# Two pooled gate tiles move from the projection into the first stage, and the rotary key tile is summed on VectorE

**Profiler page.** How to read it: one execution, slowest core, us unless ns; L and a number is a source line. 1 busy time by engine, 2 the same in 40 slices (tenths; PEclk the granted TensorE clock), 3 DMA queues, 4 the chain that set the end, 5 groups by cost and what they waited for, 6 DMA issues and landing times.

```text
span 904.9 us, 12260 instructions
## 1 busy us (share of the span) xinstructions
PE 886.4 (98%) x4754; PEld 739.5 (82%) x4754; DVE 700.5 (77%) x857; ACT 426.2 (47%) x633; POOL 204.1 (23%) x169
## 2 busy tenths in 40 slices
PE   9999999999999999999999999999999999999995
PEld 6776788888888888888888788989898978788884
DVE  5555898789997699957887385778777779988795
ACT  4655567535334444333333342645454547445444
POOL 1322200310003100001004753010002015393741
PEclk9999999999999999999999999999999999999998
DMA  9999933235462454388874663648448135685844
GB/s 358 417 419 422 414 133 111 85 114 209 137 173 99 117 163 177 127 278 312 301 295 157 163 189 114 212 126 186 163 106 187 47 140 223 242 233 189 246 170 185
DMA packets 36885, 184.08 MB, mean 203 GB/s; under 512 B 4411, under 2 KB 5819, under 8 KB 26716
## 3 DMA queue, kind: packets, MB, share of 16 engines
q1 hardware_dynamic: 32384, 146.99, 43.6%
q0 software_dynamic: 3968, 35.65, 16.2%
q10 hardware_dynamic: 476, 0.66, 0.2%
HBM read 177.39 MB, written 37.75 MB: 238 GB/s over the span
## 4 chain that ended last, share of the span: by engine, by line
PE 86%; DVE 5%; DMA 5%; ACT 3%; issue 1%; SPq 0%; POOL 0%; ACTq 0%; DVEq 0%
PE pp L2331 40%; PE pp L2361 17%; PE pp L2641 14%; PE pp L2246 4%; DMA ada_raw<-in_w_ada_dram 3%; PE pp L2222 3%; PE pp L2607 2%; DVE wo_lo L1896 1%; DVE side_lo L1892 1%; PE pp L2252 1%; DMA w_raw<-in_wb_dram 1%; PE pp L2599 1%; PE pp L2598 1%; DVE softmax_stats L1858 1%; ACT U L1144 1%
## 5 line engine op out<-in xcount | busy, mean ns | idle before, releaser
L2331 PE MATMUL pp<-h_hi,w_hi 128*128 128x512 f32 x544 | 213.4, 392 | 1.0 <-ACT U L988 1.0
L2331 PE MATMUL pp<-h_hi,w_lo 128*128 128x512 f32 x544 | 212.1, 390 | 0.0
L2331 PE MATMUL pp<-h_lo,w_hi 128*128 128x512 f32 x544 | 212.0, 390 | 0.0
L1573 DVE TENSOR_TENSOR w_lo<-w_raw,w_hi 128x1024 fp32r<-128x1024 f32 x68 | 91.4, 1344 | 63.9 <-ACT w_hi L935 63.1
L935 ACT ACTIVATE w_hi<-w_raw 128x1024 fp32r<-128x1024 f32 x68 | 71.8, 1056 | 134.6 <-PE pp L2331 114.5
L2331 PEld LDWEIGHTS pp<-h_hi,w_hi 128*128 128x128 f32 x544 | 102.3, 188 | 22.6 <-issue 1.4
L2331 PEld LDWEIGHTS pp<-h_hi,w_lo 128*128 128x128 f32 x544 | 102.2, 188 | 21.6
L2331 PEld LDWEIGHTS pp<-h_lo,w_hi 128*128 128x128 f32 x544 | 102.3, 188 | 20.4
L1896 DVE TENSOR_TENSOR wo_lo<-wo_raw,wo_hi 128x2048 fp32r<-128x2048 f32 x28 | 82.3, 2949 | 11.8 <-ACT wo_hi L1189 11.8
L2641 PE MATMUL pp<-wo_hi,side_hi 128*128 128x512 f32 x224 | 87.4, 390 | 1.4 <-DVE wo_lo L1896 1.4
L2641 PE MATMUL pp<-wo_hi,side_lo 128*128 128x512 f32 x224 | 87.3, 390 | 0.0
(11 more groups left out here) (367 smaller groups left out, 1931.9 us busy)
## 6 DMA issues: line engine op xcount, KB each, us to landing
w_raw<-in_wb_dram SPq DMA_DIRECT2D x68, 512.0 KB, 3.7
ada_raw<-in_w_ada_dram SPq DMA_DIRECT2D x15, 2048.0 KB, 13.2
w_out_sums<-in_w_out_dram POOLq DMA_DIRECT2D x16, 1024.0 KB, 9.2
w_gate_raw<-in_w_gate_dram SPq DMA_DIRECT2D x16, 1024.0 KB, 7.2
wo_raw<-w_out_sums SPq DMA_DIRECT2D x16, 1024.0 KB, 4.9
wo_raw<-in_w_out_dram SPq DMA_DIRECT2D x12, 1024.0 KB, 4.8
wa_raw<-in_wa_dram SPq DMA_DIRECT2D x14, 288.0 KB, 7.8
UG<-in_xT_dram SPq DMA_DIRECT2D x7, 512.0 KB, 8.6
```

Of the source, the lines that this page charges most:

```text
L1573: eng.tensor_tensor(lane(wb_lo, n % KW), lane(wb_raw, n % KW), lane(wb_hi, n % 2), ALU.subtract).then_inc(wb_lo_done, 1)
L2331: mm = eng.matmul(ps[i][:], w, x, start=(kk == 0 and m == 0), stop=(kk == KT - 1 and m == 2))
```

**Starting point.**

- median of 3 runs: 907.42 us (906.61 to 908.47)
- profiled execution, its time and its span: 906.77 us, 904.9 us
- TensorE matmul busy: 886.4 us, 98%
- VectorE, ScalarE, GpSimd busy: 700.5, 426.2, 204.1 us
- stretches by TensorE's instructions: first stage to 126.24 us, projection to 557.9, attention and output to 895.35, tail to 904.9
- granted TensorE clock, mean: 0.996 of full speed

**Task.**

```python
def adaln(cond, w_ada, b_ada):
    mod = jax.nn.silu(cond) @ w_ada + b_ada
    shift, scale, gate = jnp.split(mod[:, None, :], 3, axis=-1)
    return shift, scale, gate
...
        sh, sc, gt = adaln(c, w_ada[l], b_ada[l])
        sh_c, sc_c, gt_c = adaln(c_ctx[None], w_ada[l], b_ada[l])
        h_l = rmsnorm(x_l, norm_g[l]) * (1.0 + sc) + sh
        h_c = rmsnorm(x_c, norm_g[l]) * (1.0 + sc_c) + sh_c
        u_l = h_l @ w_in[l]
...
    hy = hyena_mix(u[..., OFF_HY:OFF_HY_G], lp) * jax.nn.silu(u[..., OFF_HY_G:OFF_Q])
...
    mla = att * jax.nn.silu(u[..., OFF_MLA_G:OFF_POOL])
    pool = pool_mix(u[..., OFF_POOL:OFF_POOL_G], lp["w_pool"], lp["pool_scale"]) * jax.nn.silu(u[..., OFF_POOL_G:])
    return jnp.concatenate([hy, mla, pool], axis=-1)
...
        x_l = x_l + gt * (out_l @ w_out[l])
    return rmsnorm(x_l, final_norm_g)
```

**Change tried.** Gate tiles 2 and 3 of the pooled part are multiplied in the first stage in three passes, into banks 2 and 3; they are then scaled on GpSimd, kept in device memory, and read back near the end of the projection, which has 16 groups now instead of 17. The rotary key tile loses its banks: every step's part goes into bank 7, which the modulation uses too, and VectorE adds it to a running sum in SBUF. The preparation of attention moves to earlier chunks. One left side moves from GpSimd to VectorE. The last two output chunks are multiplied token by token, and the tail's operations are reordered with them.

```diff
-A_TILES = 5
-B_GROUPS = 17
+A_TILES = 7
+A_BANKS = (0, 1, 2, 3, 4, 6)
+B_GROUPS = 16
...
-    first = [tile(0), tile(P), tile(o_kv), tile(o_kv + P), k_rope]
+    first = [tile(0), tile(P), tile(o_pg + 2 * P), tile(o_pg + 3 * P), tile(o_kv), tile(o_kv + P), k_rope]
...
+            def key_part_added(j, part):
+                n = LC if part else L
+                dst, x = k_rope[:, part * L:part * L + n], ps[7][:, 0:n]
+                eng.wait_ge(kr_part, 2 * j + part + 1)
+                if j == 0:
+                    eng.tensor_copy(dst, x).then_inc(kr_added, 1)
+                else:
+                    eng.wait_ge(kr_added, 2 * j + part - 1)
+                    eng.tensor_tensor(dst, x, dst, ALU.add).then_inc(kr_added, 1)
...
             for j in range(KT - 1):
                 first_tokens(j + 1)
-                first_context(j + 1)
+                if j != 11:
+                    key_part_added(j, 0)
+                    first_context(j + 1)
+                    key_part_added(j, 1)
...
-                if i == 4:
-                    xs, cs = ((a, hh), (a, hl)), ((a, ch), (a, cl))
-                else:
-                    xs = ((a, hh), (b, hh), (a, hl)) if first else ((a, hh), (a, hl), (b, hh))
-                    cs = ((a, ch), (a, cl), (b, ch))
+                xs = ((a, hh), (b, hh), (a, hl)) if first else ((a, hh), (a, hl), (b, hh))
...
+            def key_part_of(j, part):
+                s = j % 2
+                if part:
+                    eng.wait_ge(a_lo_done, 2 * j + 2)
+                    eng.wait_ge(kr_added, 2 * j + 1)
+                w, n = lane(wa_hi, s, AW, AW)[:, AW - P:AW], LC if part else L
+                for m, x in enumerate((c_hi, c_lo) if part else (a_hi, a_lo)):
+                    mm = eng.matmul(ps[7][:, 0:n], w, lane(x, s, n, n), start=m == 0, stop=m == 1)
+                mm.then_inc(kr_part, 1)
...
-                for i in range(A_TILES):
-                    if i == 2 and j:
-                        eng.wait_ge(a_lo_done, 2 * j + 2)
+                for i in range(6):
                     mm = tile(i, j)
...
+                    if i == 0:
+                        if j:
+                            eng.wait_ge(kr_added, 2 * j)
+                        ada_vectors(LATE if j + 1 == LATE else block_of(j + 1))
...
+                    if i == 4 - (j not in (11, 12)):
+                        modulated(eng, j + 1)
+                        if j == 11:
+                            eng.wait_ge(root_done, 2)
+                        key_part_of(j, 0)
+                    if i == 4 and j not in (11, 12):
+                        key_part_of(j, 1)
...
+            for i in range(2):
+                eng.wait_ge(evA_done, 3 + i)
+                x = late_gates[:, i * L:(i + 1) * L]
+                eng.tensor_tensor(x, x, rstd[:], ALU.mult).then_inc(a_scaled, 1)
...
+            def late_gate(i):
+                eng.wait_ge(mmA_done, KT + 2)
+                eng.activation(late_gates[:, i * L:(i + 1) * L], ps[2 + i][:], ACT.Copy).then_inc(evA_done, 1)
+
+            def late_gates_done():
+                eng.wait_ge(gates_back, 64 + 16)
+                for i in range(2):
+                    eng.activation(ug(14 + i), ug(14 + i), ACT.Silu, bias=shift_cols[:, 2 + i:3 + i], scale=1.0).then_inc(evA_done, 1)
...
-                if u == 6:
-                    eng.wait_ge(side_made, 1 + c)
-                    eng.wait_ge(mix_lo, 3 + c)
-                    eng.wait_ge(o_done, 4 + 4 * c)
-                    eng.tensor_tensor(a21, a21, a22, ALU.add).then_inc(side_made, 1)
...
+            def sixth_side(c):
+                eng.wait_ge(side_made, 2 + c)
+                eng.wait_ge(mix_lo, 3 + c)
+                eng.wait_ge(o_done, 4 + 4 * c)
+                a21 = mixed_part(0, 1, c)
+                eng.tensor_tensor(a21, a21, mixed_part(1, 1, c), ALU.add).then_inc(side_made, 1)
...
             values(7)
-            for n in range(2, 27):
+            for n in range(2, 26):
                 out_chunk(n)
+            eng.wait_ge(res_done, ended(3, 3))
             for tok in range(2):
+                out_part(26, tok)
                 out_part(27, tok).then_inc(wo_mm, 1)
...
-            for i in range(2):
-                last_root(i)
+            last_root(0)
+            last_root(1)
+            row_squares(0, 3)
+            last_root(2)
+            for i in range(3):
                 last_scale(i)
...
+            row_squares(1, 3)
+            last_root(3)
+            last_scale(3)
```

More of the change, by code:

```diff
@@ L153, in backbone @@
         spread = at("silu_spread", FREE + 13, 32 * KT)
-        shift_x, shift_c = at("shift_x", TMP + 0.5, AW), at("shift_c", TMP + 1.75, 3 * P)
-        rows = at("mod_rows", TMP + 2.5, 256)
+        shift_x, shift_c = at("shift_x", TMP + 0.5, AW), at("shift_c", TMP + 2.25, 3 * P)
+        rows = at("mod_rows", 39.5, 256)
         ada = [at(f"ada_raw{s}", p, 4096) for s, p in enumerate((16, 24, FREE + 32))]
[L158 to L162, removed]
+        wa_raw_ = at("wa_raw", FREE + 6, 2 * AW)
+        wa_first = at("wa_first", FREE + 22, EARLY * AW)
+        c_hi, c_lo = at("hc_hi", 38.5, 2 * LC, F32R), at("hc_lo", FREE + 29, 2 * LC, F32R)
+        wa_hi, wa_lo = at("wa_hi", 32, 2 * AW, F32R), at("wa_lo", 35.5, 2 * 6 * P, F32R)
+        late_gates, gates_out = at("late_gates", 35, 2 * L), nc.dram_tensor("late_gates_out", [P, 2 * L], F32, kind="Internal").ap()
         fwd_hi, fwd_raw, fwd_lo = at("fwd_hi", TAB, 1536, F32R), at("fwd_raw", TAB + 4, 1536), at("fwd_lo", TAB + 4, 1536, F32R)
@@ L341, in backbone @@
         r_kv = U[:, 7 * L:7 * L + LK]
-        pads = [U[:, 9 * L + i * 528:9 * L + (i + 1) * 528] for i in range(3)]
+        pads = [at("pool_pads", TMP, 3 * 528)[:, i * 528:(i + 1) * 528] for i in range(3)]
         WQ, WK, WV = (0, 1536), (1536, 2048), (2048, 2560)
@@ L449, in c_there, with modulated @@
             eng.wait_ge(c_in[k // 2 % 2], 16 * (k // 4) + 16)
+        def modulated(eng, k):
+            eng.wait_ge(mod_scale, k + 1)
+            if k >= EARLY:
+                eng.wait_ge(mod_done, k + 1 if k >= LATE else k - EARLY + 1)
         def chunk_done(eng, n):
@@ L580, in _ @@
                     eng.dma_start(r_kv[64:128, :], k_rope[0:64, :]).then_inc(swap_in, 16)
-                if slot == 63:
-                    eng.wait_ge(pool_done, 4)
+                if slot == 57:
+                    eng.wait_ge(g_sum, 16)
+                    eng.wait_ge(mirror_done, 4)
+                    eng.wait_ge(gates_kept, 64 + 16)
+                    eng.dma_start(UG[:, 14 * L:16 * L], gates_out).then_inc(gates_back, 16)
+                    eng.wait_ge(kr_done, 1)
                     eng.dma_start(gate_rows_[:], t["b_gate"].to_broadcast([P, D])).then_inc(gate_in[0], 16)
@@ L648, in _ @@
                     eng.dma_start(out[rows, 1024:1536], y_block(tok, 2)).then_inc(stored, 16)
-                    eng.wait_ge(fin_act, 8)
-                    eng.dma_start(out[rows, L:1024], left[:, L:2 * L]).then_inc(stored, 16)
+                    eng.wait_ge(fin_act, 7)
+                    eng.dma_start(out[rows, 0:L], left[:, 0:L]).then_inc(stored, 16)
+                    eng.wait_ge(fin_done, 8)
+                    eng.dma_start(out[rows, 1536:D], y_block(tok, 3)).then_inc(stored, 16)
             eng.wait_ge(stored, 208)
@@ L757, in side @@
             def side(u, c):
-                a11, a21, a12, a22 = (mixed_part(i, j, c) for i in range(2) for j in range(2))
-                if u == 6:
-                    eng.wait_ge(side_made, 1 + c)
-                    eng.wait_ge(mix_lo, 3 + c)
-                    eng.wait_ge(o_done, 4 + 4 * c)
-                    eng.tensor_tensor(a21, a21, a22, ALU.add).then_inc(side_made, 1)
-                elif u == 5:
-                    eng.wait_ge(side_made, 3 + c)
+                a11, a21, a12 = mixed_part(0, 0, c), mixed_part(0, 1, c), mixed_part(1, 0, c)
+                if u == 5:
                     eng.wait_ge(mix_lo, 1 + c)
@@ L795, in _ @@
             first_side(1)
-            for u in (6, 5, 3):
+            eng.wait_ge(side_made, 4)
+            right(0, (2, 3))
+            right(0, (0, 1))
+            for u in (5, 3):
                 for c in range(2):
                     side(u, c)
-            right(0, (2, 3))
-            right(0, (0, 1))
             eng.wait_ge(gain_in, 32 + 16)
@@ L898, in _ @@
             for j in range(KT - 1):
+                if j + 1 == LATE:
+                    rows_out(LATE)
+                    late_shifts()
                 rows_out(block_of(j + 1))
@@ L1240, in _ @@
                         centre(i)
+                    for i in range(2):
+                        late_gate(i)
                 if n == 0:
@@ L1246, in _ @@
                     filter_weights(0)
-                    for i in range(3):
+                    for i in range(2):
                         context(i)
@@ L1304, in _ @@
                     evacuate(2 * (n // 4))
```

(134 more changed lines are left out.)

122 lines of the change are left out of this document (52 added, 70 removed).

**Estimate beforehand.** TensorE was taken to set the time, almost back to back from the first modulated step to the last product. 22.1 - 22.0 - 2.2 - 1.3 + 0.8 = -2.6 us gave 904.8 us, range 901.5 to 908.5.

**After the run.** Change in run time: +0.32%.

The kernel with the change takes 909.75 us (median of 6, 909.23 to 911.66), the kernel before 907.21 us on the same chip: a ratio of 1.0032, 95% interval 1.002 to 1.0045. It is slower by some 2.5 us, where 2.6 us less was forecast.

The account below looks back on a forecast made before the run.

Parts of the forecast that it names:

- The step that failed: First stage: VectorE takes two sums a step, each step is 1.4 us longer, about what they cost, so little delay.
- 0.8 us for all new waits: Shared-bank handshake and attention preparation, with four chunks fewer to hide in: new waits add 0.8 us.
- The strongest way to the other side: First stage: TensorE waits some 0.4 us a step for VectorE's sums, 6 us over 16 steps, about 910 us; slower 0.18.
- The moved passes: Gate tiles: 96 passes add 22.1 us in the first stage, 96 fewer save 22.0 us in the projection.
- The waits for the w_ada transfers: First stage: 1.4 us more matmul a step for 131 KB more weights makes TensorE's 2.2 us wait vanish.
- the one for w_scale: First stage: TensorE's 0.8 us wait for the w_scale transfer stays.
- +22.1 - 22.0 - 2.2 us: Gate passes added in the first stage, passes removed from the projection, and the w_ada wait removed.
- the term of -1.3 us: Tail: ScalarE's four scalings of 2.54 us become two, saving 1.3 us; VectorE's last-token products stay behind the last matmul.

**Why the prediction was wrong.**

The prediction was 904.8 us, a gain of 2.6 us; the kernel took 909.75 us, 2.5 us more than before.

**Main cause, shown: TensorE is held by the key tile's sums.** They lie in the bank that the modulation's products also need, and VectorE frees it only when it comes to the addition in its own order. Without the sums and their waits the kernel took 903.72 us, 6.0 us less. With operations of the same size on VectorE, but no exchange until the last step, 14 steps of the first stage took 116.76 us instead of 123.10 us, as fast as without any sum (116.73 us), and the kernel 906.18 us. So 3.6 of the 6.0 us go with the exchange alone; the other 2.5 us come with the additions' load at the end of the stage, where VectorE is behind, and in part through TensorE's clock, which fell there.

**The step that failed** was that each step is longer by 1.4 us, about what the two additions cost, and so little delay is to be expected: 0.8 us for all new waits, where the exchange alone added 6.4 us to 14 steps. That weighed VectorE's load against the time of a step. But the addition does not run when its operands are there; it runs when everything ahead of it in VectorE's order is done. Steps 2 to 10 of the first stage's 16 (0 to 15) passed without a wait, at 8.14 us each. In four others a long piece of work stood ahead: two reciprocals (3.53 us) in step 11, which cost 2.29 us, and in steps 1, 13 and 14 the sine's range reduction or the tokens' scaling, with one operation drawn out by some 1.5 us while GpSimd was subtracting weights; these three cost 2.3 us of waits. In step 12, and once more in step 11, TensorE had only three passes of its own to cover the addition (0.6 us). The strongest way to the other side had the mechanism and the total, 6 us and 910 us, but as 0.4 us in every step, which is not what the trace shows.

**The load counts too, at the end of the stage.** There VectorE was busy for 25.91 of 26.59 us. When only the two reciprocals were moved behind the addition, the 2.29 us wait vanished, but step 12 to 13 grew by 0.88 us, and the kernel gained 0.9 us in all (908.84 us). In its profiled execution the clock fell to 0.50 near the stage's end as well (150.70 to 153.90 us), so not all that is missing is VectorE's. Even so, a single wait can't be priced by its length when the engine waited for has no slack behind it.

**The moved passes were right.** 96 passes for 96 passes: the projection lost 22.28 us against 22.0 forecast, and a step of the first stage without waits takes 8.14 us, 1.43 us more than the 6.71 us before, against 1.4 forecast. The waits for the w_ada transfers, 2.2 us, vanished, as forecast; the one for w_scale, 0.8 us and expected to stay, was 0.3 us. That the change without its sums is 3.5 us faster than the kernel before is in line with these terms: +22.1 - 22.0 - 2.2 us, and 1.5 us of attention and output, make -3.6 us.

**The tail: the term of -1.3 us brought -0.1 us.** ScalarE's last scaling did fall from 2.54 to 1.33 us. But the reordering put the gate of the third token's last block ahead of the first two tokens' scaling, and their first store was issued at 894.58, 3.4 us before the last matmul's end, where it had been 890.35, 5.0 us before. The stores then filled the tail: DMA share 0.92 at 352 GB/s to the end, where the tail before had a share of 0.71, and only 0.26 from 896 to 898 us. The first store after and before, then windows of before:

```profile
894.58 0.82 SPq L660 DMA_DIRECT2D out_dram<-product  x2
...
890.35 0.82 SPq L643 DMA_DIRECT2D out_dram<-product  x2
...
895.35:904.90 9.55, 0.00 (x0) 0.00 (x0) 3.83 (x8) 3.52 (x8) 0.00 (x0) 0.64 0.71 269
...
896.00:898.00 2.00, 0.00 (x0) 0.00 (x0) 1.93 (x6) 1.15 (x4) 0.00 (x0) 1.00 0.26 100
```

With the first two tokens scaled earlier the span ended 7.8 us after the last matmul instead of 9.45 us, in one trace; by the median that kernel was no faster (910.72 us). The forecast followed the last token's chain alone and left out the transfers of those before it.

**Not forecast:** attention and output product gained 1.47 us. TensorE's waits for pt_lo there fell from 1.9 to 1.5 us, and its 1.4 us wait for wo_lo vanished. Which of the reorderings did this wasn't tried.

**What to carry to other kernels.**

A small operation that frees a shared bank costs what stands ahead of it in its engine's order, not its own duration: before a sum is moved out of TensorE's banks, list what the other engine does between two such sums, and look for the longest piece. Read its length where GpSimd is at work too: one operation of VectorE took 1.94 us instead of 0.42. A wait that vanishes is a gain only as far as the engine waited for has slack behind it; here 0.88 us of a 2.29 us wait came back one step later. In a tail that ends with stores, look at when the first store is issued, and not only at the last token's chain.

**What the runs showed of the hardware.**

A wait in the first stage could cost twice. After the 2.30 us wait in step 11, one execution had TensorE's granted clock at 0.50 (1.2 GHz, the lower of its two levels) from about 117 to 119.5 us, and 32 products took 3.56 us instead of 1.93. The kernel after has the same wait, and in its profiled execution, of 909.23 us, the clock stayed at 1.00. In two other kernels, the one with the reciprocals moved behind the addition and the one with the additions' load but no exchange, the clock fell around the end of the 20 products of one column for the shift, to 0.50 at 147 to 150 us in one of them; 512-column passes were then 0.43 us apart instead of 0.23. In the kernel after, and in the one without sums, the same 20 products left it at 1.00. What decides it is open. Two of the six executions after took 911.6 us, at a mean clock of 0.995, the other four 909.23 to 909.99 us, at 0.997 or 0.998; where it fell is known only of the profiled ones. The Trainium skill (TensorE: Matmul & The Clock Gate, What's actually happening) tells of a gate with these two levels that follows how busy the engine has been; the rows show these two levels, but not why the same wait was followed by the lower one in one execution and not in another.

Some executions lost 7 to 10 us at once: one of 918.37 us (reciprocals moved) among nine of 908.15 to 910.79, and two of 910.14 and 911.19 us (no sums) among eight of 902.38 to 904.67. In the trace of the first, VectorE's weight subtraction, 2.8 us on the mean of the kernel after, took 11.63 us while GpSimd added left sides (start, duration, line, tile):

```profile
800.64 5.06 POOL L785 TENSOR_TENSOR UG<-UG 128x1024 f32<-128x1024 f32 x2
...
800.85 11.63 DVE L1955 TENSOR_TENSOR wo_lo<-wo_raw,wo_hi 128x2048 fp32r<-128x2048 f32 x1 [4.75 <-ACT wo_hi L1212]
...
805.35 4.98 POOL L788 TENSOR_TENSOR UG<-UG 128x1024 f32<-128x1024 f32 x2
```

VectorE's operation ends only after the four of GpSimd, and TensorE waited 5.1 us for it. In the execution of 910.14 us two such subtractions took 13.11 us, and TensorE idled for 5.0 us; the one of 911.19 us was not profiled. The Trainium skill (SBUF — State Buffer, SBUF: two separate sides) says that VectorE with two SBUF inputs and GpSimd share a port that one holds for a whole instruction; the trace agrees, and here VectorE waited through four such instructions and not one.
